# Dilated attention with the distance-four pattern scored by residue classes and a query order by classes of sixteen

**Profiler page.** One profiled execution on the slowest core, in us unless ns is written; L12 is line 12 of the kernel. 1 busy time (PEld: TensorE's weight loads), 2 busy tenths in 40 slices (PEclk: granted clock), 3 DMA queues, 4 the chain that ended last, 5 costly groups with the idle time before them and its releaser, 6 DMA issues.

```text
span 1483.5 us, 31928 instructions; the slowest of 8 cores (1478.2 to 1483.5 us)
## 1 busy us (share of the span) xinstructions
PE 1435.8 (97%) x11748; PEld 1103.0 (74%) x11748; DVE 1058.6 (71%) x1477; ACT 506.9 (34%) x1012; POOL 470.5 (32%) x519
## 2 busy tenths in 40 slices
PE   4999999999999999999999999999999999999995
PEld 2666556888657766667888888888888888886574
DVE  0399999999867745976847758568476575683876
ACT  0211232343388822563042050240430512402565
POOL 5000000000110043533806526347065263361343
PEclk9999999999999999999999999999999999999998
DMA  9994785334869792564455558566666575595023
GB/s 137 156 170 76 150 169 130 87 97 101 152 109 180 168 199 67 121 104 86 73 100 86 86 86 143 86 100 115 101 117 104 94 135 92 90 166 104 23 78 129
DMA packets 68070, 169.41 MB, mean 114 GB/s; under 512 B 7456, under 2 KB 37824, under 8 KB 66896
## 3 DMA queue, kind: packets, MB, share of 16 engines
q0 software_dynamic: 37536, 114.37, 48.3%
q1 hardware_dynamic: 30384, 53.00, 13.3%
HBM read 259.40 MB, written 39.12 MB: 201 GB/s over the span
## 4 chain that ended last, share of the span: by engine, by line
PE 87%; DVE 4%; issue 3%; ACT 3%; DMA 2%; POOL 1%; DVEq 0%; ACTq 0%; POOLq 0%
PE ps L1543 41%; PE ps L776 23%; PE ps L1448 6%; PE ps L1466 5%; PE ps L1492 3%; DVE acc L1711 2%; DMA xo_s<-xo 2%; PE ps L793 1%; PE ps L928 1%; PE ps L882 1%; PE ps L807 1%; ACT cB L994 1%; PE ps L921 1%; PE ps L889 1%; PE ps L924 1%
## 5 line engine op out<-in xcount | busy, mean ns | idle before, releaser
L1760 DVE TENSOR_TENSOR acc<-ps,acc 128x516 f32<-128x516 f32 x328 | 224.5, 692 | 63.9 <-PE ps L1543 58.0
L1142 DVE SCALAR_TENSOR_TENSOR cacc<-u_ext,pch_s,cacc 128x1062 f32<-128x1062 bf16 x210 | 264.1, 1316 | 1.1
L776 PE MATMUL ps<-xo_s,slots 128*128 128x344 bf16 (+2 forms) x1248 | 186.0, 311 | 0.0
L776 PEld LDWEIGHTS ps<-xo_s,slots 128*128 128x128 bf16 x1248 | 122.0, 98 | 63.6 <-issue 0.4
L1639 ACT COPY sb<-ps 128x516 f32<-128x516 f32 x72 | 42.1, 585 | 357.6 <-PE ps L1543 357.6
L1377 POOL TENSOR_TENSOR ln_Q<-ln_Q,ln_g 128x344 f32<-128x344 f32 (+2 forms) x89 | 91.2, 1025 | 140.4 <-ACT ln_g L1595 138.1
L611 POOL DMA_DIRECT2D slots<-winP x34 | 18.2, 575 | 366.7 <-PE ps L776 357.4
L1543 PE MATMUL ps<-dT,pc 128*128 128x258 bf16 x896 | 116.9, 272 | 2.2 <-DVE pc L1362 2.2
L1737 DVE TENSOR_TENSOR sb<-ps,sb 128x516 f32<-128x516 f32 x72 | 49.7, 691 | 96.2 <-PE ps L1543 96.2
L1543 PE MATMUL ps<-hidden,pc 128*128 128x258 bf16 x896 | 116.6, 273 | 1.5 <-DVE acc L1760 0.9
L1543 PE MATMUL ps<-hidden,dsum 128*128 128x258 bf16 x896 | 117.1, 272 | 0.4 <-DVE hidden L1778 0.4
(11 more groups left out here) (204 smaller groups left out, 2793.3 us busy)
## 6 DMA issues: line engine op xcount, KB each, us to landing
pc<-wupP POOLq DMA_DIRECT2D x64, 512.0 KB, 6.2
pc<-wdnP POOLq DMA_DIRECT2D x64, 512.0 KB, 7.0
slots<-winP POOLq DMA_DIRECT2D x34, 512.0 KB, 10.2
xr<-xTP SPq DMA_DIRECT2D x24, 344.0 KB, 5.4
pc<-woutP POOLq DMA_DIRECT2D x16, 512.0 KB, 11.5
ks<-ck SPq DMA_DIRECT2D x8, 1020.0 KB, 11.9
vs<-cv SPq DMA_DIRECT2D x8, 1020.0 KB, 16.8
yT<-acc SPq DMA_DIRECT2D x32, 200.0 KB, 2.0
```

Source lines behind the costliest of these rows:

```text
L776: mm = pe.h.matmul(out, l, r, start=(i == 0), stop=(i == n - 1))
L1142: dve.h.scalar_tensor_tensor(out=o, in0=i_, scalar=pch[:, ch, j:j + 1], in1=o, op0=ALU.mult, op1=ALU.add).then_inc(*M.up("tap", ch, j))
L1760: op = dve.h.tensor_tensor(out=a, in0=pp, in1=a, op=ALU.add)
```

**Old kernel.**

| what | before |
|---|---|
| time, median of 3 (lowest to highest) | 1485.24 us (1483.89 to 1486.28) |
| the profiled execution: its time / span of its slowest core | 1484.63 us / 1483.5 us |
| spans of the 8 cores | 1478.2 to 1483.5 us |
| granted TensorE clock, mean of each core | 0.994 to 0.996 |
| TensorE busy | 1435.8 us (97%) |
| VectorE, ScalarE, GpSimd busy | 1058.6, 506.9, 470.5 us |
| moved by the core's DMA queues | 169.41 MB |

**Task.**

```python
DILATED_PATTERNS = ((128, 1), (512, 4), (2048, 16))   # (window, dilation)

def dilated_band_attention(q, k, v, dil, band):
    # causal window: keys at distances 0, dil, 2*dil, ..., window behind the query
    ...
    mask = (delta >= 0) & (delta <= band) & (kpos >= 0)
    s = jnp.where(mask[:, None], s, -jnp.inf)
    lse = jax.nn.logsumexp(s, axis=-1)
    p = jnp.exp(s - lse[..., None])
    o = jnp.einsum('brnqhk,brnkhd->brnqhd', p, vv)
    ...

def combine_patterns(outs, lses):
    w = jax.nn.softmax(jnp.stack(lses), axis=0)
    return jnp.einsum('pnth,pnthd->nthd', w, jnp.stack(outs))
```

**Modification.** The distance-four pattern gets score blocks of its own, Z0 to Z3, one for each residue of four: keys and queries of one residue, 128 keys by 256, 128 and 128 queries. The distance-one pattern is scored on two key blocks for each query block: X and Y for each half. With A and B that makes ten score blocks for each head. Masks hold only zeros and ones, three in number. Queries stand by residues of sixteen in the two output banks, and keep that order in the attention output, the convolution branch and all stages behind; the host permutes the residual input and the result. The values of the distance-four pattern come from DRAM in a layout by residues of four (v4), one load for a pair of heads. Each of the ten exponential blocks has one buffer. Core of the diff:

```diff
-SEGS = [[(0, 0, 4)], [(-1, 0, 4)], [(-2, 0, 3), (3, 3, 4)], [(-4, 0, 1), (1, 1, 4)], [(-3, 0, 2), (2, 2, 4)]]
+NEAR = {"X": [(0, 0, 2), (3, 3, 4), (-1, 0, 1)], "Y": [(1, 1, 3), (2, 2, 4)]}
+SCORES = {"Z0": -5, "Z1": -4, "Z2": -3, "Z3": -2, "X0": -1, "Y0": 0, "A": 1, "B": 2, "X1": 5, "Y1": 6}
+VALUES = [("Z%d" % c, 0) for c in range(4)] + [("X0", 0), ("Y0", 0), ("R", 0)] \
+    + [("Z%d" % c, 1) for c in range(4)] + [("X1", 1), ("Y1", 1), ("R", 1)]
+LAST = {name: max(k for k, (v, f) in enumerate(VALUES) if v == name or (v == "R" and name in "AB")) for name in SCORES}
...
-    items, pvs = [], []
-    for h in range(8):
-        items += [(h, 0, b) for b in range(5)] + ([(h, "A")] if h == 0 else []) + [(h, "B")]
-        items += [(h, 1, b) for b in range(5)] + ([(h + 1, "A")] if h < 7 else [])
-        pvs += [(h, f, b) for f in range(2) for b in range(6)]
     s_at = {2: 0, 4: 1, 5: 2, 7: 3, 8: 4, 10: 5, 11: 6, 13: 7}
-    wo_at = (49, 57, 67, 73, 80, 88)
-    steps, later, wo = [], [], 0
-    for n in range(len(items) + 5):
-        if n < len(items):
-            steps.append(("S", n) + items[n])
-        if n == len(items) + 1:
+    wo_at = (57, 66, 78, 85, 93, 102)
+    scores = {5 + 14 * h + at: (h, name) for h in range(8) for name, at in SCORES.items()}
+    steps, later, wo, last = [], [], 0, None
+    for n in range(5 + 14 * 8):
+        if n in scores:
+            last = scores[n]
+            steps.append(("S", n) + last)
+        if n == 5 + 14 * 8 - 4:
             steps.append(("out0", 0))
         if n >= 5:
-            h, f, b = pvs[n - 5]
-            steps.append(("PV", h, f, b))
-            if b == 5:
-                later.append((n + 1, ("norm", h, f)))
-                if f == 1 and h % 2 == 1 and h // 2 + 2 < 4:
+            h, k = (n - 5) // 14, (n - 5) % 14
...
+    vscr_4 = [vscr_d[hp][512:2048, :].rearrange("(b m c) n -> m b (c n)", b=3, c=4) for hp in range(4)]
-    EP = [at("EP%d" % i, TMP + i * 1024, [128, 512], BF16) for i in range(6)]
+    v4 = [at("v4_%d" % i, VNO + i * 6144, [128, 3, 4, 256], BF16) for i in range(2)]
+    E_AT = [("X0", TMP), ("Y0", TMP + 1024), ("X1", TMP + 2048), ("Y1", TMP + 3072), ("Z0", TMP + 4096), ("Z1", TMP + 5120),
+            ("Z2", CV + 16960), ("Z3", CV + 17984), ("A", CV + 19008), ("B", CV + 20032)]
+    E_OF = {name: at("E" + name, o, [128, 512], BF16) for name, o in E_AT}
...
+    def v4_load(sp, hp):
+        for i in range(4):
+            sp.wait_ge("vscr%d" % i, 0)
+        if hp >= 2:
+            sp.wait_ge("att", "pv", 2 * hp - 3, 13)
+        sp.h.dma_start(out=v4[hp % 2].rearrange("p b c n -> p b (c n)"), in_=vscr_4[hp]) \
+            .then_inc(*M.up16("v4_%d" % (hp % 2), hp))
...
-                if len(item) == 2:
-                    f, b = item
-                    qv = QT[:, h, f * 512:(f + 1) * 512]
-                    for rel, i0, i1 in SEGS[b]:
+                if name[0] in NEAR:
+                    f, i = int(name[1]), 0
+                    for rel, i0, i1 in NEAR[name[0]]:
                         j = 8 + 4 * f + rel
-                        mm = pe.h.matmul(bk[:, i0 * 128:i1 * 128], KT[:, h, j * 128:(j + 1) * 128],
-                                         qv[:, i0 * 128:i1 * 128], start=True, stop=True)
+                        n = (i1 - i0) * 128
+                        mm = pe.h.matmul(bk[:, i:i + n], KT[:, h, j * 128:(j + 1) * 128],
+                                         QT[:, h, f * 512 + i0 * 128:f * 512 + i1 * 128], start=True, stop=True)
+                        i += n
+                elif name[0] == "Z":
+                    c = int(name[1])
+                    kz = KT[:, h, :].rearrange("p (b m c) -> p c b m", b=4, c=4)[:, c]
+                    qz = qc[h % 2].rearrange("p (j c x) -> p c j x", j=4, c=4)[:, c]
+                    pe.wait_ge("qc", h, 3)
+                    for blk, x0, x1, i in ((2, 0, 64, 0), (3, 32, 64, 256), (1, 0, 32, 384)):
+                        mm = pe.h.matmul(bk[:, i:i + 4 * (x1 - x0)].rearrange("p (j x) -> p j x", j=4), kz[:, blk, :],
+                                         qz[:, :, x0:x1], start=True, stop=True)
                 else:
                     kv = cls(KT[:, h, :])
-                    r0 = 8 * "AB".index(item[0])
-                    pe.wait_ge("qc", h, 1 if r0 == 0 else 3)
+                    r0 = 8 * "AB".index(name)
+                    pe.wait_ge("qc", h, 3)
                     for r in range(8):
                         mm = pe.h.matmul(bk[:, r * 64:(r + 1) * 64], kv[:, r0 + r, :],
                                          qc[h % 2][:, (r0 + r) * 64:(r0 + r + 1) * 64], start=True, stop=True)
...
             elif kind == "PV":
-                h, f, b = key
+                h, k = key
+                name, f = VALUES[k]
                 ob, db = 4 + f, 6 + f
-                if b < 5:
-                    e = E_OF[(h, f, b)]
-                    pe.wait_ge("em", h, f, b)
-                if b == 0:
+                if k % 7 == 0:
                     take(ob)
                     take(db)
                     pe.wait_ge("ms", 1)
                     pe.wait_ge("val", 0)
                     pe.wait_ge("vc", h // 2, 15, 1)
-                if b == 5:
+                    pe.wait_ge("v4_%d" % (h // 2 % 2), h // 2)
+                if name == "R":
                     pe.wait_ge("em", h, "B")
                     for j in range(2):
-                        ex = EX[h % 2][j].rearrange("p (r x) -> p r x", r=8)
-                        mm = pe.h.matmul(cls(banks[db])[:, 8 * j:8 * j + 8, :], val[:, 1, :], ex[:, :, 32 * f:32 * f + 32],
-                                         start=False, stop=(j == 1))
+                        ex = E_OF["AB"[j]].rearrange("p (r x) -> p r x", r=8)[:, :, 32 * f:32 * f + 32]
+                        mm = pe.h.matmul(banks[db][:, 256 * j:256 * j + 256].rearrange("p (r x) -> p r x", r=8), val[:, 1, :],
+                                         ex, start=False, stop=(j == 1), skip_group_check=True)
                     mm.then_inc(*M.up("att", "dn", h, f))
                     pe.wait_ge("v16_%d" % (h // 2 % 2), h // 2)
                     for r in range(16):
                         x0 = r % 8 * 64 + 32 * f
-                        mm = pe.h.matmul(cls(banks[ob])[:, r, :], v16[h // 2 % 2][:, r, h % 2 * 128:(h % 2 + 1) * 128],
-                                         EX[h % 2][r // 8][:, x0:x0 + 32], start=False, stop=(r == 15))
+                        mm = pe.h.matmul(banks[ob][:, r * 32:(r + 1) * 32], v16[h // 2 % 2][:, r, h % 2 * 128:(h % 2 + 1) * 128],
+                                         E_OF["AB"[r // 8]][:, x0:x0 + 32], start=False, stop=(r == 15), skip_group_check=True)
                     held[ob] = ("oA", h, f)
                     held[db] = ("lnd", h, f)
                 else:
-                    if f == 1 or b == 0:
-                        pe.h.matmul(banks[db], ones_b, e, start=(b == 0), stop=False)
+                    e = E_OF[name]
+                    pe.wait_ge("em", h, name)
+                    if name[0] == "Z":
+                        c = int(name[1])
+                        e0 = e[:, 0:256].rearrange("p (j x) -> p j x", j=4)[:, :, 32 * f:32 * f + 32]
+                        e1 = e[:, 256:384].rearrange("p (j x) -> p j x", j=4)
+                        e2 = e[:, 384:512].rearrange("p (j x) -> p j x", j=4)
+                        parts = [(1, e0, ones_b), (0, e2, val[:, 0, :])] if f == 0 else [(2, e1, ones_b), (1, e0, ones_b)]
+                        for i, (blk, ex, one) in enumerate(parts):
+                            od, oo = [banks[b].rearrange("p (j c x) -> p c j x", j=4, c=4)[:, c] for b in (db, ob)]
+                            pe.h.matmul(od, one, ex, start=(i == 0), stop=False, skip_group_check=True)
+                            mm = pe.h.matmul(oo, v4[h // 2 % 2][:, blk, c, h % 2 * 128:(h % 2 + 1) * 128], ex,
+                                             start=(i == 0), stop=False, skip_group_check=True)
                     else:
-                        for rel, i0, i1 in SEGS[b]:
-                            pe.h.matmul(banks[db][:, i0 * 128:i1 * 128], val[:, 0, :] if rel < 0 else ones_b,
-                                        e[:, i0 * 128:i1 * 128], start=False, stop=False)
-                    for rel, i0, i1 in SEGS[b]:
-                        j = 8 + 4 * f + rel
-                        mm = pe.h.matmul(banks[ob][:, i0 * 128:i1 * 128], VN[:, j, h * 128:(h + 1) * 128],
-                                         e[:, i0 * 128:i1 * 128], start=(b == 0), stop=False)
-                mm.then_inc(*M.up("att", "pv", h, f, b))
+                        i = 0
+                        for rel, i0, i1 in NEAR[name[0]]:
+                            j, n = 8 + 4 * f + rel, i1 - i0
+                            ex = e[:, i * 128:(i + n) * 128].rearrange("p (t r x) -> p t r x", t=n, r=16)
```

(157 more changed lines are left out.)

**Outcome.** The edit cost 0.57% of the run time.

The change made the kernel slower: 1493.84 us median (1493.15 us the lowest) beside 1485.24 us, a ratio of 1.0057 with a 95% interval of 1.0041 to 1.0073, some 8.5 us. The forecast was 1474 us, so the miss is 20 us. Executions in which one die of the chip ran slower, at a lower clock, are left out of every ratio.

What follows compares the result with a forecast made beforehand. The prediction took TensorE to bound attention (80.6 of 83.2 us busy). Saving 13.6 us, less 1 us for stalls and perhaps 1.5 us for a late load, gave about 11 us net: 1474 us, range 1469 to 1482.

Steps and rivals of the forecast that it cites:

- the saving of 13.6 us: Attention, on TensorE's path: fewer matmul columns and contiguous denominator writes save 1.7 us a head, 13.6 us over 8 heads.
- its own four terms: Attention, per head: fewer score blocks 0.44, fewer denominator and value columns 0.87, contiguous distance-sixteen denominators 0.35, following values 0.1 us.
- The feared slow writes: Near pattern's runs of eight at strided price: 11 us, with waits and slower reads ending at 1491 us; slower 0.06.
- The new order in the stages behind costs nothing there, since queries stay columns: Stages behind attention: keeping the new query order was claimed to add no time.
- A late cache or v4 load costs perhaps 1.5 us: Attention, transfer engines already 0.90 busy: four added v4 loads, two inside the stage; a late load costs perhaps 1.5 us.
- 1 us for stalls: Attention, ScalarE: eight exponentials in a row beside a normalisation, with single E buffers; 1 us allowed.
- the 11 us that were forecast net: Whole kernel: the 13.6 us matmul saving less stalls and a late load, about 11 us faster, 1485.2 to 1474 us.

Runs made afterwards that it cites:

- the run with both edits: The changed kernel with swish in token order and no cache loads for heads 1 to 7: ratio to before 0.9955, 1480.1 us.

**Why the prediction was wrong.**

- **The main cause.** The measured loss of 8.5 us has two sources, and the forecast named neither. The swish activations of the convolution branch, which now make the new order, start attention 7.9 us later; put back in token order they gave 5.5 us. In attention itself the saving of 13.6 us was used up: TensorE stood idle for 8.8 us because its instructions landed late behind other transfers, and the granted clock fell.
- **The matmul time saved: about right.** The forecast was 13.6 us less in attention, from 89.2 us to 75.6 (its own four terms, 0.44, 0.87, 0.35 and 0.1 us a head, add to 14.1). With the swish in token order and most transfers of the stage left out, the cores without a long gap took 75.4 to 76.5 us, at a clock of 1.00; the kernel before had a low clock for 3.4 us, so a little of the difference is the clock's. The pair of distance-sixteen denominators fell from 0.39 to 0.22 us, and the near pattern, written in runs of eight, cost 0.44 us for the 512 columns each of denominators and values, the full rate. The feared slow writes, the strongest way named to the other side, did not occur. That the time came out near the 1491 us named for them is chance.
- **"The new order in the stages behind costs nothing there, since queries stay columns": the first step that failed.** The order has to be made somewhere, and the swish of the convolution branch makes it, on ScalarE, just ahead of attention. Three such activations rose from 1.83 to 2.79 us. ScalarE also copies the last queries out of PSUM, so TensorE waited 8.4 us for it instead of 1.1, and attention started 7.9 us later. With the swish alone put back in token order attention started at 433.7 instead of 440.8 us, and the ratio to before fell from 1.0057 to 1.002; with the cache loads left out in both, the same step gave 8.0 us. The profile before showed it: ScalarE busy for 10.0 of the 10 us ahead of attention, and the first wait of attention ended by ScalarE. The price of the strided form stood in no row; that the engine had no slack did. The page "SBUF — State Buffer" (section "Door 1: The DMA port swizzle") of the Trainium skill says that fp32 accesses within a line of 16 bytes run at full bandwidth, and that wider steps pay. The trace agrees for this read, which steps 64 bytes, though read and write order were not tried apart. The exponentials of the near pattern read PSUM in the same stride and stayed at 0.60 us.
- **"A late cache or v4 load costs perhaps 1.5 us", and 1 us for stalls: the second step that failed.** Full transfer engines were named and the wrong victim was priced. TensorE did not wait for these loads. It stood idle for 8.8 us in gaps that no wait explains, two of them inside groups without a wait. The granted clock was 0.50 for the first 4 us of attention, behind the wait for ScalarE, and fell again at two of the gaps, to 0.83 and 0.66 of full in two windows of 10 us. Together these took back what the fewer columns had saved.
- **What makes the gaps: many instructions for each us together with full transfer engines.** The change takes attention from 1072 to 1304 matmuls, and in less time. The kernel before, with its matmuls cut shorter but the same columns and transfers, had 6.3 us of such gaps instead of 1.3, and attention rose from 89.2 to 95.0 us. With the cache loads of seven heads left out as well, 1.3 us were left. On the changed kernel the same loads left out gave 7 us. That the missing thing is the instructions shows in the transfers: TensorE's program comes in packets of 16 KB on a DMA queue of its own (q8, 11 packets during attention), and each of the five gaps ended 1.3 to 1.5 us after such a packet had landed, as did all 151 gaps of 0.5 us or more in eight traces, after 0.8 to 1.8 us. In the changed kernel three of the packets started 0.3 to 0.5 us before TensorE stood still, 4 or 5 weight loads ahead; with the cache loads left out, while the transfer engines were idle, they started about 100 weight loads ahead. The page "Runtime: NRT & Kernel Launch" of the Trainium skill (section "Instruction fetch mechanics") says that each engine's instructions come by a DMA queue of its own in blocks of 256, which is mostly hidden. The trace agrees with the queue and with packets of 16 KB, and shows that here the fetch was not hidden.
- **How it adds up.** Against 76.4 us on the quiet core, attention of the changed kernel took 14.1 us more. Gaps are 8.0 us of it (8.8 against 0.8), waits for queries and masks 1.5 (3.8 against 2.3), and by difference some 4.6 us are the clock. With the swish and the cache loads both changed the ratio was 0.9955, and without the late value loads too 0.9941, 9 us faster than before and near the 11 us that were forecast net. Those kernels leave transfers out, so they show where the saving went and are no better versions.
- **What stays open:** what holds the start of a packet back. A full share alone does not: in the run with both edits a window of 10 us had the DMA share at 0.99 and 19 matmuls for each us without such a gap, and the gap of 3.8 us came right behind it. It is open too why a gap of 3 us survives on two cores of eight and not on the others with the loads cut this far.

**What to carry to other kernels.**

A new order of data has a price where it is made: find the instruction that writes it, and ask whether its engine releases the next stage. Where a change trades columns for more and shorter matmuls, count matmuls for each us beside the DMA share; at 12 for each us with full transfer engines this kernel stood still for at most 1.3 us, and at about 17 between the gaps for 2.4 to 11.5 us of 90, as core and kernel went. An idle stretch marked "issue" in the middle of a group without a wait is the sign; the packets of the engine's instruction queue, set beside its end, are the test. A cheaper matmul stage also gives nothing back if the engine that releases it has become later.

**What the runs showed of the hardware.**

- TensorE writes PSUM in runs of eight fp32 at full rate (256 columns in 0.11 us), while the same writes with a stride of 64 bytes between elements took 0.18 to 0.21 us.
- ScalarE's activation of 352 fp32 elements rose from 0.67 to 0.95 us (medians) with a stride of 64 bytes in SBUF; its activation of 512 elements from PSUM with that stride stayed at 0.60 us.
- TensorE's instructions came in packets of 16 KB on DMA queue q8, one for 116 to 118 weight loads with their matmuls in attention of the changed kernel. A gap ended 0.8 to 1.8 us after a packet landed (151 gaps in eight traces), at the same weight load on different cores.
- With about 17 matmuls for each us between the gaps and a DMA share near 1, TensorE lost 1.2 to 1.6 us at a time, four times in 38 us (and 0.4 once), in the kernel before with short matmuls; at a share of 0.01 to 0.02 the changed kernel lost nothing in this way with 18 for each us.
- The granted clock was 0.51 from 475.4 to 478.9 us, behind a gap of 1.8 us, and from 506.1 to 513.1 us, at a gap of 2.4 us, in the changed kernel, but 1.00 behind another gap of 2.1 us. After 8.4 us without work it was 0.50 for the first 4 us of attention. In the kernel with short matmuls it stayed at 1.00 behind gaps of 1.2 to 1.6 us on the slowest core, and fell to 0.50 behind one of 2.3 us on another.
